# A decoder block in five parts of 1, 2, 2, 2 and 1 token blocks instead of four parts of two

## The chip, the cores and the metric

The kernel runs on one core of a Trainium2 chip. The metric is the device time of one execution in microseconds (us); all arithmetic is fp32. Engines are named as the profile names them: PE is TensorE (PEld its weight loads), DVE is VectorE, ACT is ScalarE, POOL is GpSimd, SP is SyncE.

## What is computed

The reference is one decoder block over 1024 tokens of width 1024, with 16 meta tokens ahead of them. Two token mixers read the same input, a gated linear recurrence (8 heads, chunks of 16 tokens) and latent attention (16 heads). They are merged by sigmoid gates and one output projection, and a layer norm follows. Then each token picks 128 experts (8 heads, the 16 best of a product of two key sets) out of 16384, and each expert is one row of a table `u` and one row of a table `v`.

```
ya = hgrn2_branch(hq, hf, hi, hg, ...) @ w_proj_hgrn
yb = mla_branch(cq, ckv, kr, ...) @ w_proj_mla
mixed = (sigmoid(ga) * ya + sigmoid(gb) * yb) @ w_out
h = layer_norm(ALPHA * h + mixed)
...
s_top, i_top = top_k(s, 16)                  # per head, for both halves of the query
best, sel = top_k(s_top[0] + s_top[1], 16)   # over 16 x 16 sums
u = take(u_table, experts)                   # (tokens, 128 experts, 1024)
act = gelu(einsum('tkd,td->tk', u, h)) * softmax(best)
h = layer_norm(ALPHA * h + einsum('tk,tkd->td', act, take(v_table, experts)))
```

The recurrence carries a state from token to token and the attention is causal, so the tokens are worked through in order.

## The kernel before

The 1024 tokens are 8 blocks of 128, and a **part** is two blocks (`TOK` = 256 tokens, `NB` = 2, `PARTS` = 4). Each part goes through five stages in turn, and at the end of each stage `end_stage` makes PE, DVE, ACT and SP wait for one another:

- *hgrn*: the recurrence. `head` is called for 8 heads; each head has four weight tiles of 512 KB (F, G, Q, I), each with one buffer, and projects the whole part with them (`project`). A chain of `NPAIR` = 8 steps follows, one per 32 tokens: PE makes a product (`St`), DVE adds it to the state (L1353), PE uses the state (`inter`). The projections of the next head are put between the steps.
- *latent*: seven projections with the compressed queries and keys.
- *attend*: for each of 16 heads, `jobs_of` lists the projections: rotated queries and queries of the part ("qr", "qn"), then keys and values ("kn", "v") **of all tokens so far, made anew in every part**. They are laid into the 8 slots of the two **items** (a head with one block of queries) of the head before. An item is scores, softmax, transposes of the probabilities, and values.
- *mix*: 8 output tiles, for each four products, 40 matmuls over 2.5 MB of weights, each weight with one buffer.
- *norm*: the output projection (4 MB of weights), the layer norm, and transposes of its result.

Beside the stages of a part run the experts of the part before, in three pieces. `rank` on DVE, with `rank_queries` and `rank_scores` on PE, picks the experts; it runs in the hgrn stage of the next part, head by head. Then come the **steps** q, of which each block has 128: POOL gathers with one indirect DMA a row of `u` for each of 128 tokens (512 KB), DVE takes the dot products (L1074), and 136 steps later (`LAG`) POOL gathers the 128 rows of `v` of one token, which PE adds up (`v_token`, four narrow products side by side in the array). Two rings of 6 buffers hold the gathered rows.

The order of stage work and expert steps is written out by hand. Each engine calls `until(goal(part, stage, x))` between its pieces of stage work, which does the expert steps up to the number that `goal` works out from a table: the steps that a part does beside hgrn, latent, attend, mix and norm.

```
QUOTA = {1: (44, 10, 140, 48, 14), 2: (44, 10, 142, 46, 14), 3: (44, 10, 146, 44, 12), 4: (48,)}
SPARE = 12
```

An engine that comes to such a place waits there until the gathered rows are in. Part 0 has no experts beside it. After the last part comes the **tail**: the ranking of the last part, with 48 steps beside it, and the steps that are left, up to 1160 (1024 + 136). At its start goal is 3 × 256 - 12 = 756.

## Time and profile before

| | |
|---|---|
| median of 3 runs | 5052.49 us (5047.84 to 5056.99) |
| the profiled execution | 5078.66 us, its span 5076.9 us |
| granted TensorE clock over the span | 0.882 |
| PE busy | 4230.3 us (83%), 19476 records |
| DVE busy | 2543.2 us (50%) |
| POOL busy | 2269.8 us (45%) |
| software DMA queue (the gathers) | 1073.87 MB |
| hardware queue of SP (weights) | 286.15 MB |

All times of the trace are from the one profiled execution. A busy share of PE is not PE at its peak, since ends of matmuls are modelled. An fp32 matmul of the program leaves two records in the trace: the mix stage issues 8 × 40 = 320 matmuls in a part, and 640 records stand there.

### The profile page before, as it was taken

The page shows a single profiled execution, that of the slowest core. Times are in us where ns is not written, and L with a number is a line of the kernel's source. Part 1 is how long each engine was busy: PE and PEld are TensorE (multiplying, and loading weights), DVE is VectorE, ACT ScalarE, POOL GpSimd, SP SyncE. Part 2 cuts the span into 40 slices and gives each one's busy share as a digit, 9 for nine tenths or more (in the row PEclk, how much of TensorE's full clock was granted, in tenths as well). Part 3 has the DMA queues.
Part 4 walks back from the last instruction along what each step waited for, and adds up shares of the span by engine and source line. Part 5 has one row for each costly group of instructions (what it writes and reads, how often), then busy time and mean ns, then how long its engine had stood idle before and what let it go on. Part 6 is the DMA issues. An engine that isn't in the chain of part 4 may idle for free.

```text
span 5076.9 us, 51986 instructions
## 1 busy us (share of the span) xinstructions
PE 4230.3 (83%) x19476; PEld 2594.7 (51%) x19476; DVE 2543.2 (50%) x6173; ACT 665.3 (13%) x1420; POOL 2269.8 (45%) x2052
## 2 busy tenths in 40 slices
PE   8988988878978888899989888899989755666676
PEld 6876867755446576555556576555547431000000
DVE  2522027877533488644533488655543386444420
ACT  0112011112100111111200111122210010000000
POOL 0000001135755323567655322466655345777765
PEclk9989998889999899999889899999999876566689
DMA  4311434468999766889889866788889777999998
GB/s 144 117 42 42 139 140 158 132 223 267 335 342 366 284 216 233 293 319 335 296 312 369 298 215 215 272 310 316 298 305 360 274 246 274 372 395 402 409 374 338
DMA packets 370761, 1367.54 MB, mean 269 GB/s; under 512 B 41296, under 2 KB 45648, under 8 KB 363600
## 3 DMA queue, kind: packets, MB, share of 16 engines
q0 software_dynamic: 294912, 1073.87, 58.1%
q1 hardware_dynamic: 74448, 286.15, 15.8%
q10 hardware_dynamic: 1152, 4.19, 0.2%
q8 instruction: 157, 2.57, 0.2%
q14 instruction: 92, 0.75, 0.0%
HBM read 1359.85 MB, written 4.19 MB: 269 GB/s over the span
## 4 chain that ended last, share of the span: by engine, by line
PE 51%; DVE 16%; POOL 13%; DMA 12%; issue 7%; ACT 2%; DVEq 0%; PEldq 0%; PEld 0%; SPq 0%; ACTq 0%; POOLq 0%
PE PS L434 50%; DMA ARENA<-in_v,ARENA 10%; POOL ARENA L1582 7%; POOL ARENA L1572 7%; DVE ARENA L1074 3%; ACT ARENA L809 1%; PE PS L725 1%; DVE ARENA L1369 1%; DMA ARENA<-in_wout 1%; DVE ARENA L1254 1%; DVE ARENA L1313 1%; DVE ARENA L1259 1%; DVE ARENA L1218 1%; DVE ARENA L1246 1%; DVE ARENA L1472 1%
## 5 line engine op out<-in xcount | busy, mean ns | idle before, releaser
L434 PE MATMUL PS<-ARENA 128*128 128x256 f32 (+7 forms) x15184 | 3459.8, 464 | 748.7 <-DMA ARENA<-in_v,ARENA 437.1
L434 PEld LDWEIGHTS PS<-ARENA 128*128 128x128 f32 (+3 forms) x15184 | 2057.0, 177 | 2017.1 <-DMA ARENA<-in_v,ARENA 1000.7
L1572 POOL DMA_INDIRECT ARENA<-in_u,ARENA x1024 | 1161.8, 1135 | 2310.8 <-DVE ARENA L1074 1238.3
L1074 DVE CUSTOM_DVE_ANT_0 ARENA<-ARENA 128x1024 f32<-128x1024 f32 x1024 | 1224.5, 1219 | 362.0 <-DMA ARENA<-in_u,ARENA 361.1
L1582 POOL DMA_INDIRECT ARENA<-in_v,ARENA x1024 | 1107.8, 1082 | 477.0 <-issue 244.3
L809 ACT ACTIVATE ARENA<-PS 128x256 f32<-128x256 f32 (+6 forms) x608 | 261.1, 442 | 2678.2 <-PE PS L434 2675.4
L1472 DVE TENSOR_REDUCE ARENA<-PS 128x1 f32<-128x144 f32 (+7 forms) x128 | 99.2, 775 | 639.2 <-PE PS L434 639.0
L434 PE MATMUL PS<-ARENA,ckvn 128*128 128x128 f32 (+1 forms) x1536 | 203.3, 281 | 9.9 <-ACT ARENA L969 9.2
L434 PE MATMUL PS<-krT,ARENA 64*128 64x512 f32 (+3 forms) x448 | 199.4, 525 | 0.0
L434 PE MATMUL PS<-ckvn,ARENA 128*128 128x512 f32 (+2 forms) x512 | 181.8, 476 | 7.0 <-ACT ARENA L809 5.9
L434 PEld LDWEIGHTS PS<-ARENA,ckvn 128*128 128x128 f32 (+1 forms) x1536 | 173.3, 179 | 21.5 <-ACT ARENA L969 11.5
L809 ACT ACTIVATE ARENA<-PS,ARENA 128x144 f32<-128x144 f32 (+7 forms) x128 | 96.5, 754 | 642.5 <-DVE ARENA L1474 642.5
L1501 DVE TENSOR_TENSOR ARENA<-PS,ARENA 128x256 f32<-128x256 f32 x32 | 13.6, 425 | 307.9 <-PE PS L434 307.9
L809 ACT ACT_TABLE_LOAD x106 | 136.0, 1283 | 106.0 <-PE PS L434 103.0
L1353 DVE SCALAR_TENSOR_TENSOR ARENA<-ARENA,PS 128x128 f32<-128x128 f32 x192 | 66.6, 347 | 155.1 <-PE PS L434 154.6
L434 PEld LDWEIGHTS PS<-krT,ARENA 64*128 64x128 f32 x448 | 68.9, 193 | 115.7 <-issue 110.3
L1505 DVE TENSOR_TENSOR ARENA<-PS,ARENA 128x256 f32<-128x256 f32 x32 | 13.6, 425 | 222.1 <-PE PS L434 222.1
L725 PEld LDWEIGHTS PS<-C,ARENA 128*128 128x128 f32 (+1 forms) x704 | 78.9, 137 | 86.6 <-issue 74.5
L725 PE MATMUL PS<-C,ARENA 128*128 128x128 f32 (+1 forms) x704 | 120.5, 288 | 0.0
L434 PEld LDWEIGHTS PS<-ckvn,ARENA 128*128 128x128 f32 x512 | 84.4, 194 | 53.1 <-issue 32.9
L1096 DVE BATCH_NORM_STATS2 ARENA<-ARENA 128x6 f32<-128x512 f32 x16 | 10.3, 684 | 193.7 <-ACT ARENA L809 193.7
L809 ACT ACTIVATE ARENA<-ARENA 128x32 f32<-128x32 f32 (+3 forms) x64 | 24.1, 377 | 546.1 <-DVE ARENA L1083 283.0
(147 smaller groups left out, 1937.4 us busy)
## 6 DMA issues: line engine op xcount, KB each, us to landing
ARENA<-in_whg SPq DMA_DIRECT2D x144, 512.0 KB, 4.7
ARENA<-in_wmix SPq DMA_DIRECT2D x96, 512.0 KB, 6.2
ARENA<-in_wmix SPq DMA_DIRECT2D x32, 1024.0 KB, 6.2
ARENA<-in_wpq SPq DMA_DIRECT2D x64, 512.0 KB, 4.8
ARENA<-in_wh SPq DMA_DIRECT2D x64, 448.0 KB, 5.2
ARENA<-in_wout SPq DMA_DIRECT2D x8, 2048.0 KB, 10.9
ARENA<-in_u,ARENA POOLq DMA_INDIRECT x1024, 6.3
ARENA<-in_v,ARENA POOLq DMA_INDIRECT x1024, 6.4
```

Source lines behind the costliest of these rows:

```text
L434: return pe.matmul(out, lhsT, rhs, start=start, stop=stop, skip_group_check=True)
L725: last = pe.transpose(wide(bk)[0:r, cols(s)], PR[n % 2][:, P * t:P * t + r], ident)
L809: return act.activation(out, in_, func, **kw).then_inc(sem[done], 1)
L1074: dve.tensor_tensor_reduce(UR[slot], UR[slot], HB2[B // NB % 2][:, B % NB, :], 1.0, 0.0, ALU.mult, ALU.add, GA[B % 2][:, k:k + 1]).then_in ...
L1218: yield from wave(lambda s: dve.max_index(tI(s)[:, 8:16], tV(s)[:, 8:16], S(s)), 2 * NB, 5, "dv", B1)
L1246: tt(OH.rearrange("p (n r) -> p n r", r=TOP), bsf.rearrange("p b j z -> p (b j z)").unsqueeze(2).to_broadcast([P, NB * TOP * 2, TOP]), C[: ...
L1254: last = tt(oh[:, b], oh[:, b], tif[:, b].unsqueeze(1).to_broadcast([P, TOP, 2, TOP]), ALU.mult)
L1259: dve.tensor_reduce(osum.rearrange("p b j z -> p (b j z)"), OH.rearrange("p (n r) -> p n r", r=TOP), AX, ALU.add).then_inc(sem["dvc"], 1)
L1353: stt(Spp[(p + 1) % 2] if p < NPAIR - 1 else S_all[:, h, :], Spp[p % 2] if p else S_all[:, h, :], Dp[:, p:p + 1], bank(3 if p % 2 == 0 els ...
L1472: dve.reduce_max(smx[:, i:i + 1], PS[:, 0:nk], AX).then_inc(sem["mx"], 1)
L1572: pool.indirect_dma_start(UR[n % NU], None, a["u"], bass.IndirectOffsetOnAxis(ap=EIDX2[part % 2][:, B % NB, k:k + 1], axis=0)).then_inc(go ...
L1582: pool.indirect_dma_start(VR[T % NV], None, a["v"], bass.IndirectOffsetOnAxis(ap=VIDX2[part % 2][:, B % NB, t:t + 1], axis=0)).then_inc(go ...
```

## The change

`BLOCKS = (1, 2, 2, 2, 1)` replaces the four parts of two blocks. What was a constant (tokens, blocks, pairs of a part, first block) comes from `sizes(part)`; buffers keep the size of two blocks, and a part with one block uses their first half, so that its projections have 128 columns instead of 256 and its recurrence four steps per head instead of 8. The quotas are new, the slots of the attention's projections in a one-block part are 4 instead of 8 (the values in the last one), and between two steps of the recurrence PE and DVE put twice as much other work in such a part.

```diff
-TOK = 256
-PARTS = SEQ // TOK
-NB = TOK // P
+BLOCKS = (1, 2, 2, 2, 1)
+PARTS = len(BLOCKS)
+FIRST = [sum(BLOCKS[:i]) for i in range(PARTS + 1)]
+PART = [i for i, n in enumerate(BLOCKS) for _ in range(n)]
+PLACE = [b for n in BLOCKS for b in range(n)]
...
-QUOTA = {1: (44, 10, 140, 48, 14), 2: (44, 10, 142, 46, 14), 3: (44, 10, 146, 44, 12), 4: (48,)}
+QUOTA = {1: (44, 6, 56, 16, 6), 2: (44, 10, 144, 44, 14), 3: (44, 10, 146, 44, 12), 4: (44, 8, 120, 24, 10), 5: (54,)}
 SPARE = 12
...
-    return TOK * (part - 1) - SPARE + sum(QUOTA[part][:n]) + int(x * QUOTA[part][n])
+    return sum(sum(QUOTA[i]) for i in range(1, part)) - SPARE + sum(QUOTA[part][:n]) + int(x * QUOTA[part][n])
+
+def sizes(part):
+
+    n = BLOCKS[part]
+    return n, n * P, n * P // PAIR, FIRST[part]
...
-            nk, nfull = META + TOK * (part + 1), NB * (part + 1)
+            nk, nfull = META + P * FIRST[part + 1], FIRST[part + 1]
...
-            return [(what, arg, i * 8 // len(out)) for i, (what, arg) in enumerate(out)]
+            if BLOCKS[part] == 1:
+                early = sum(what in ("qr", "qn", "kn") for what, _ in out)
+                return [(what, arg, i * 3 // early if i < early else 3) for i, (what, arg) in enumerate(out)]
+            return [(what, arg, i * 4 * BLOCKS[part] // len(out)) for i, (what, arg) in enumerate(out)]
...
-                                last = mm(bank(b), w[:, kt, :], XT[:, kt, :], kt == 0, kt == KD - 1)
+                                last = mm(bank(b), w[:, kt, :], XT[:, kt, 0:TOK], kt == 0, kt == KD - 1)
...
-                        for _ in range(4 if part else 2):
+                        for _ in range((32 if part else 16) // NPAIR):
                             next(more, None)
...
-                        next(following_gates, None)
-                        rank_on(5)
-                        until(goal(part, "hgrn", (h + (p + 1) / 10) / HG))
+                        for _ in range(MAXPAIR // NPAIR):
+                            next(following_gates, None)
+                        rank_on(40 // NPAIR)
+                        until(goal(part, "hgrn", (h + 0.8 * (p + 1) / NPAIR) / HG))
```

The rest of the diff passes these sizes on. Three places show what stands in the program now. In them ARENA is the memory in which nearly all tiles lie, PS is the accumulator, and a shape is that of one output.

**PE, hgrn stage of the last part, two steps of the recurrence** (128x128 first: `St`; then projections; 128x32: the use of the state). Before:

```order
L434 MATMUL PS<-ARENA 128x128
L434 MATMUL PS<-ARENA 128x256 x4
L434 MATMUL PS<-ARENA 128x32
L434 MATMUL PS<-ARENA 128x128
L434 MATMUL PS<-ARENA 128x256 x4
```

and in the change (the 128x256 are the ranking's queries, which are of the two blocks of part 3; the 20 ahead of the state's use are narrow projections with the products of the head):

```order
L465 MATMUL PS<-ARENA 128x128 x20
L465 MATMUL PS<-ARENA,S_all 128x32
L465 MATMUL PS<-ARENA 32x512 x4
L465 MATMUL PS<-ARENA 128x128
L465 MATMUL PS<-ARENA 128x256 x8
L465 MATMUL PS<-ARENA 128x32
```

Each step holds 8 other matmuls instead of 4, and there are 4 steps instead of 8. Over the whole program, PE's list has 11163 matmuls instead of 10166: 2415 of 256 columns instead of 3220, and 4994 of 128x128 instead of 3256.

**DVE, the same stage, from one step of the recurrence to the next** (1353/1418 is the state, 1074/1121 an expert's dot product, 1214 to 1218 and 1265 to 1269 the ranking, 1290, 1355 and 1358 the next head's gates). Before:

```order
L1353 SCALAR_TENSOR_TENSOR ARENA<-ARENA,PS 128x128
L1290 TENSOR_SCALAR ARENA<-ARENA,small 128x256
L1215 MAX_INDEX ARENA<-ARENA 128x8
L1216 MATCH_REPLACE ARENA<-ARENA 128x128 x4
L1353 SCALAR_TENSOR_TENSOR ARENA<-ARENA,PS 128x128
```

and in the change:

```order
L1418 SCALAR_TENSOR_TENSOR ARENA<-ARENA,PS 128x128
L1355 TENSOR_SCALAR ARENA<-ARENA,small 128x128
L1358 TENSOR_TENSOR ARENA<-ARENA,C 128x128
L1266 MAX_INDEX ARENA<-ARENA 128x8
L1267 MATCH_REPLACE ARENA<-ARENA 128x128 x4
L1268 MAX ARENA<-ARENA 128x8 x4
L1269 MAX_INDEX ARENA<-ARENA 128x8
L1121 ISA ARENA<-ARENA 128x1024
L1121 ISA ARENA 128x1
L1143 BN_STATS ARENA<-ARENA 128x6 x2
L1145 BN_AGGR ARENA<-ARENA 128x2
L1418 SCALAR_TENSOR_TENSOR ARENA<-ARENA,PS 128x128
```

Ten pieces of the ranking of two blocks stand between two states instead of five, and the gates' rows are half as wide.

**PE, attend stage of the last part, the projections and values at the end of an item** (`PS<-ckvn,ARENA 128x512` are keys, `PS<-ARENA,ckvn 128x128` values, 32x512 an expert's `v` rows, and the first 128x512 and krT rows behind them the next item's scores). Before, between the items of one head:

```order
L434 MATMUL PS<-ARENA,ckvn 128x128 x8
L725 MATMUL PS<-C,ARENA 128x128 x4
L434 MATMUL PS<-ARENA,ckvn 128x128 x8
L434 MATMUL PS<-ARENA 32x512 x4
L725 MATMUL PS<-C,ARENA 128x128 x3
L725 MATMUL PS<-C,ARENA 16x128
```

and in the change:

```order
L465 MATMUL PS<-ARENA 128x128 x5
L465 MATMUL PS<-ARENA,ckvn 128x128 x16
L465 MATMUL PS<-ckvn,ARENA 128x16 x2
L465 MATMUL PS<-ARENA,ckvn 16x128 x2
L465 MATMUL PS<-ARENA 32x512 x4
L465 MATMUL PS<-ARENA 128x512
L465 MATMUL PS<-krT,ARENA 128x512
```

The two value jobs and the job of the last 16 keys stand one behind the other, just ahead of the scores.

## Rows read from the trace of the kernel before

**Rows 1.** The page: busy time by engine, then PE in 40 slices.
```profile
PE 4230.3 (83%) x19476; PEld 2594.7 (51%) x19476; DVE 2543.2 (50%) x6173; ACT 665.3 (13%) x1420; POOL 2269.8 (45%) x2052
...
PE   8988988878978888899989888899989755666676
```
**Rows 2.** Windows: parts 0 to 3 and the tail.
```profile
core 0: us, PE busy (x) PEld busy (x) DVE busy (x) ACT busy (x) POOL busy (x), PEclk, DMA share, GB/s
0.00:717.50 717.50, 634.00 (x3095) 507.39 (x3095) 187.74 (x495) 102.10 (x273) 0.20 (x4) 0.93 0.31 104
717.50:1710.10 992.60, 851.47 (x3997) 595.94 (x3997) 593.64 (x1483) 145.57 (x323) 419.11 (x360) 0.91 0.73 258
1710.10:2857.20 1147.10, 1018.96 (x4958) 659.59 (x4958) 634.03 (x1557) 179.90 (x359) 597.99 (x513) 0.92 0.82 296
2857.20:4031.40 1174.20, 1063.32 (x5438) 696.19 (x5438) 654.67 (x1541) 197.88 (x391) 569.90 (x512) 0.95 0.80 286
4031.40:5076.90 1045.50, 662.59 (x1989) 135.61 (x1989) 473.12 (x1097) 39.85 (x74) 682.62 (x665) 0.70 0.91 347
```
**Rows 3.** Windows of single stages: hgrn, attend, mix and norm of part 0.
```profile
66.50:266.40 199.90, 188.39 (x1048) 162.10 (x1045) 104.83 (x233) 33.85 (x55) 0.00 (x0) 0.95 0.33 114
...
309.00:523.00 214.00, 182.67 (x880) 131.29 (x879) 49.87 (x184) 47.91 (x177) 0.00 (x0) 0.93 0.14 44
523.00:668.00 145.00, 139.93 (x640) 122.68 (x640) 10.20 (x24) 7.42 (x18) 0.00 (x0) 0.98 0.48 152
668.00:717.50 49.50, 32.76 (x81) 15.30 (x81) 10.01 (x20) 6.42 (x11) 0.00 (x0) 0.83 0.43 170
```
**Rows 4.** Windows: hgrn and attend of part 1, attend of part 2.
```profile
717.50:1037.50 320.00, 272.61 (x1345) 232.03 (x1345) 241.13 (x748) 53.65 (x85) 39.84 (x37) 0.86 0.44 148
...
1073.00:1446.90 373.90, 325.83 (x1571) 193.75 (x1570) 231.39 (x477) 69.68 (x195) 240.63 (x197) 0.95 0.86 299
...
2076.00:2601.30 525.30, 477.20 (x2315) 258.60 (x2315) 255.83 (x524) 100.65 (x223) 366.47 (x296) 0.93 0.87 311
```
**Rows 5.** Windows: hgrn, attend, mix and norm of part 3.
```profile
2857.20:3187.90 330.70, 290.01 (x1529) 232.04 (x1529) 260.99 (x783) 56.95 (x92) 88.95 (x89) 0.90 0.66 230
...
3224.00:3786.00 562.00, 528.38 (x2815) 296.80 (x2811) 280.69 (x516) 118.65 (x255) 347.15 (x303) 0.99 0.85 298
3786.00:3967.90 181.90, 167.03 (x808) 125.40 (x808) 55.98 (x104) 9.97 (x22) 88.20 (x80) 0.98 0.93 358
3967.90:4031.40 63.50, 43.24 (x128) 16.52 (x128) 24.02 (x44) 6.42 (x11) 27.40 (x25) 0.82 0.72 262
```
**Rows 6.** Groups by line and shape in the mix stage of part 0.
```profile
L434 PE MATMUL PS<-ARENA 128*128 128x256 f32 x640 | 139.9, 382 | 4.4 <-DMA ARENA<-in_wmix 4.4
L434 PEld LDWEIGHTS PS<-ARENA 128*128 128x128 f32 x640 | 122.7, 192 | 21.6 <-issue 4.7
```
**Rows 7.** Groups by line and shape in the attend stage of part 3.
```profile
L434 PE MATMUL PS<-ARENA 128*32 128x512 f32 x604 | 91.8, 611 | 9.3 <-DMA ARENA<-in_v,ARENA 9.3
...
L434 PE MATMUL PS<-ARENA,ckvn 128*128 128x128 f32 x512 | 65.1, 280 | 9.9 <-ACT ARENA L969 9.2 <-ACT ARENA L809 0.7
L434 PE MATMUL PS<-ckvn,ARENA 128*128 128x512 f32 x128 | 63.3, 618 | 5.9 <-ACT ARENA L809 5.9
```
**Rows 8.** Windows: one head of the ranking in the tail, two blocks.
```profile
4053.31:4069.31 16.00, 11.86 (x56) 8.51 (x56) 15.35 (x66) 2.71 (x4) 0.00 (x0) 0.89 0.31 117
```
**Rows 9.** Windows of the tail: ranking, both gathers, `v` gathers alone; then POOL's `u` gathers in them.
```profile
4031.40:4230.00 198.60, 114.94 (x434) 63.85 (x435) 150.30 (x527) 16.71 (x31) 77.73 (x71) 0.72 0.70 242
4230.00:4866.60 636.60, 399.52 (x983) 50.46 (x982) 311.72 (x552) 13.00 (x24) 479.19 (x462) 0.63 0.98 380
4866.60:5076.90 210.30, 148.13 (x573) 21.30 (x573) 11.10 (x20) 10.14 (x19) 125.69 (x134) 0.92 0.90 345
...
4031.40:4230.00 198.60, 40.24 (x35) 0.72 0.70 242
4230.00:4866.60 636.60, 228.20 (x228) 0.63 0.98 380
```

More of the change, by code:

```diff
@@ L33 @@
 PAIR = 2 * CHUNK
-NPAIR = TOK // PAIR
+MAXPAIR = MAXT // PAIR
 HG = 8
@@ L315, in build_program @@
                 JOBS[part, m, "done"] = dict(made)
-            for n in range(NB * MH):
+            for n in range(BLOCKS[part] * MH):
                 ITEMS[part, n] = []
-                tiles = list(range(NB * part + n % NB + 2))
+                tiles = list(range(FIRST[part] + n % BLOCKS[part] + 2))
                 for c in range(0, len(tiles), 4):
@@ L339, in in_item @@
         def in_item(part, n, k):
-            return goal(part, "attend", (n + k / 4) / (NB * MH))
+            return goal(part, "attend", (n + k / 4) / (BLOCKS[part] * MH))
         @block.sync
@@ L532, in v_indices, with bank @@
                 pe.wait_ge(sem["eidx"], PH * (part + 1))
-                for b in range(NB):
-                    last = pe.transpose(bank(4)[:, cols(b)], EF[:, b, :], ident)
+                for b in range(BLOCKS[part]):
+                    last = pe.transpose(wide(4)[:, cols(b)], EF[:, b, :], ident)
                 last.then_inc(sem["vt"], 1)
             for part in range(PARTS):
+                NB, TOK, NPAIR, first = sizes(part)
+                def bank(i):
+                    return bank_of(i, TOK)
                 def project(g, name):
@@ L701, in scores @@
                     q = qr[m // 2 % 2]
-                    pe.wait_ge(sem["exp"], NB * MH * part + n)
+                    pe.wait_ge(sem["exp"], MH * first + n)
                     for x in (6, 2):
@@ L784, in _ @@
                 for b in range(NB):
-                    pe.wait_ge(sem["n8"], NB * part + b + 1)
+                    pe.wait_ge(sem["n8"], first + b + 1)
                     for kt in range(KD):
@@ L878, in softmax, with bank @@
                 act.wait_ge(sem["dvc"], H * DVC)
-                run(ge, gd, ACT.Exp, "gex")
+                nb = BLOCKS[H // PH]
+                run(ge[:, 0:nb], gd[:, 0:nb], ACT.Exp, "gex")
             for part in range(PARTS):
+                NB, TOK, NPAIR, first = sizes(part)
+                def bank(i):
+                    return bank_of(i, TOK)
                 def forget(g):
@@ L1036, in _ @@
                 for b in range(NB):
-                    n = NB * part + b
+                    n = first + b
                     act.wait_ge(sem["n2"], n + 1)
@@ L1045, in _ @@
                 for b in range(NB):
-                    act.wait_ge(sem["hT"], NB * part + b + 1)
+                    act.wait_ge(sem["hT"], first + b + 1)
                     for j in range(2):
@@ L1272, in take_indices, with bank @@
                 dve.wait_ge(sem["vt"], part + 1)
-                dve.tensor_copy(VIDX2[part % 2], bank(4).rearrange("p (b t) -> p b t", b=NB)).then_inc(sem["vidx"], 1)
+                nb = BLOCKS[part]
+                dve.tensor_copy(VIDX2[part % 2][:, 0:nb], wide(4)[:, 0:nb * P].rearrange("p (b t) -> p b t", b=nb)
+                                ).then_inc(sem["vidx"], 1)
             for part in range(PARTS):
+                NB, TOK, NPAIR, first = sizes(part)
+                def bank(i):
+                    return bank_of(i, TOK)
+                sg, sg2, f, fs, eb, est, ebi, qd16, ki, ks16, qd32, ks32, _, ksT, sc, t2, y1, _, std, rs = (
+                    x[:, 0:TOK] for x in heads)
+                fm, Dp = fmw[:, 0:TOK + 1], Dpw[:, 0:NPAIR]
+                crs_, cstd_, kta_, ktb_, qra_, qrb_, sga_, sgb_, mm1_, mm2_ = (
+                    x[:, 0:TOK] for x in (crs, cstd, kta, ktb, qra, qrb, sga, sgb, mm1, mm2))
+                ends = halves(eb)[:, :, :, CHUNK - 1:CHUNK]
+                NOTSTART, END = C[:, C_NS:C_NS + TOK], C[:, C_END:C_END + TOK]
                 ranks = rank(part - 1) if part else iter(())
@@ L1385, in _ @@
                 end_stage(dve, 5 * part)
-                t0 = META + TOK * part
+                t0 = META + P * first
                 busy[0] = part > 0
@@ L1467, in _ @@
                     if n < NB * MH:
-                        N = NB * MH * part + n
+                        N = MH * first + n
                         i = n % 2
```

369 lines of the change are left out of this document (196 added, 173 removed).

## The prediction

> **What bounds the kernel now.** I read the page first, then windows cut at the barriers between stages, then groups by shape for prices. PE is busy 83% of the span, at 0.8 to 0.9 in the slices up to the 31st and at 0.5 to 0.7 in the last nine [rows 1]. The windows say why: in parts 0 to 3 PE is busy 634.0 + 851.5 + 1019.0 + 1063.3 = 3568 of 4031 us (88 to 91% in each) while DMA has room (shares 0.31 to 0.82), so these parts are bound by PE. The tail is not: PE 662.6 of 1045.5 us, DMA share 0.91 [rows 2], and 0.98 in its middle, where 228 steps take 636.6 us, 2.79 us a step [rows 9]. The two ends are where something is idle: part 0 has no gathers, the tail has no stage work. The change shortens both ends and pays in PE work in the middle.
>
> **Prices, from the nearest rows.**
> - A record of 256 columns costs PE 139.9 / 640 = 0.219 us [rows 6].
> - One of 128 columns costs 65.1 / 512 = 0.127 us; these are the value projections, each with a weight tile of its own, as the narrow projections will be [rows 7]. So halving the columns takes off 42%, not 50%. Lower bound 0.110, half of 0.219. Upper bound 0.192, the duration of one weight load [rows 6], if such loads did not overlap. I take 0.127, the only row with this shape.
> - Keys and values of one block for one head: (63.3 + 65.1) / (8 × 16) = 1.00 us [rows 7].
> - An expert step costs PE 4 × 91.8 / 604 = 0.61 us [rows 7], DVE 1.3 us (311.7 us for 228 steps with a little else, see [rows 9]), and DMA two gathers, 1.05 MB.
> - Ranking two blocks for one head costs DVE 15.35 us [rows 8]; one block about 9.
>
> The Trainium skill (TensorE: Matmul & The Clock Gate, LDWEIGHTS) has a weight load take its column count over 1.2, in ns, whatever the contraction: 107 ns for 128 columns. By that page the floor of a narrow record would be 0.107 us and the added PE work about 70 us less (1738 more 128x128 matmuls, two records each, 0.02 us each), which leaves the forecast on the same side.
>
> **The PE work that is added**, outside the tail. Narrow projections: without the ranking a part has 664 (192 for F, G, Q, 56 latent, 320 mix, 96 queries), so two one-block parts in place of a two-block part cost 2 × 1328 × 0.127 - 1328 × 0.219 = 46 us. Keys and values are made anew for 1 + 3 + 5 + 7 + 8 = 24 blocks instead of 2 + 4 + 6 + 8 = 20: 4 × 16 × 1.00 = 64 us. One more ranking (part 0's) stands beside stages, 256 × 0.127 = 33 us. And 834 steps instead of 756 are done before the tail: 78 × 0.61 = 47 us. Sum 190 us, where PE is the bound.
>
> **Part by part.**
>
> *Part 0*, one block, nothing beside it. Meta tokens 66.5 as before. hgrn: 384 wide records become narrow (-35), 128 of the I projection's 256 go (-16), about half of the remaining 71 us goes (-36), and the waits nearly stay (the recurrence has half the steps, but less beside each): 199.9 - 87, plus 11 for thinner cover, makes 124. Latent 32 of 42.6 (266.40 to 309.00 between the windows of [rows 3]). Attend [rows 3]: PE 182.7 falls to 94 (queries 42 to 24, keys and values 32 to 16, items half of 109), with 20 us of waits 114, of 214. Mix 640 × 0.127 = 81 plus waits for weights, 88 of 145.0; its 21 MB then want 240 GB/s with nothing else on the queues. Norm 34 of 49.5. Sum 458 instead of 717.5.
>
> *Part 1*, blocks 1 and 2. It is the old part 0 (651 us after the meta tokens) with a one-block ranking and 128 dot products. Ranking added 120 us to hgrn between parts 0 and 1 [rows 3, 4]; for one block I take 72, so hgrn 272. Latent 33. Attend has one key block more than the old part 0: between 214.0 and 373.9 less 49 for its `v` steps and their waits, 275. Mix 150, norm 58. Sum 788.
>
> *Part 2*, blocks 3 and 4: the old parts 1 and 2 enclose it. hgrn 325, latent 36, attend 479 (between 373.9 plus the `v` work that it lacked, 433, and 525.3), mix 188, norm 67: 1095.
>
> *Part 3*, blocks 5 and 6, between old parts 2 and 3: attend 545, the rest as before: 1163. Parts 1 to 3 together are 3046.
>
> *Part 4*, block 7, with 206 steps and the ranking of two blocks beside it. Its PE work [rows 5]: hgrn 290 - 35 - 16 - 41 = 198, latent 30, attend 24 + 128 (keys and values of all 8 blocks, the same as for two query blocks) + 10 + half of the items 131 + 120 × 0.61 = 366, mix 81 + 15 = 96, norm 22: 712. But here PE is less the bound than anywhere. In hgrn DVE has 7 × 15.35 for the ranking, 44 × 1.3 for dot products and some 60 of narrow gates, about 225, more than PE's 198, and both alternate: each step of the recurrence has PE wait until DVE has done ten pieces of ranking. Old part 3 took 1.14 times its larger busy time (330.7 for 290.0); I take 280, between 1.14 and 1.33 times 225. Attend: two value jobs and the last keys' job stand back to back ahead of the scores, through one accumulator bank, so each waits for a copy; 3 to 4 us an item where there was 1 (33.6 us idle over 32 items [rows 5]): 430. Mix: 21 MB of weights and 24 steps, 46 MB at the 358 GB/s of [rows 5], 130. Latent 32, norm 43. Sum 915, 203 of it PE's waiting.
>
> *Tail*: 326 steps instead of 404. The ranking took 198.6 us with 35 gathers of `u`, DMA share 0.70 [rows 9]. Now one block is ranked, 72 us of DVE, with 54 steps (70 of DVE, 54 × 2.79 = 151 of DMA): about 176. Then 136 steps at 2.7, 362, and the end with `v` alone as before, 210.3. Sum 748, a gain of 297.
>
> **The sum.** 458 + 788 + 1095 + 1163 + 915 + 748 = 5167 us of span, against 5076.9. Gains at the ends 260 + 297 = 557; parts 1 to 4 take 3961 where parts 1 to 3 took 3313.9, 647 more. With 1.8 us around the span, and this execution being 5078.66 where the median of three is 5052.49 (a factor of 0.9948), the forecast is **5142 us**, 1.8% slower. A difference of 0.2%, 10 us, is about what a measurement can tell.
>
> **Rivals.**
> - **The last part stays bound by PE (faster).** If hgrn, attend and mix of part 4 overlap as well as old part 3's, its 712 us of PE work take 712 / 0.906 = 786 us instead of 915, the span is 5038, the time 5013. For it: each two-block part held 88 to 91% with ranking beside it; the slots of values were placed for one block. Against it: DVE's 225 us over PE's 198 in hgrn. It decides in part 4: under about 825 us the kernel is faster than before. Chance 0.18 for this side.
> - **About no change**: part 4 at 825 give or take 10, or narrow records at 0.110, which take off 59 us, with parts 2 and 3 each 15 us better. 0.07.
> - **Narrow records cost a full weight load.** At 0.192 the one-block parts pay 1328 × 0.065 = 86 us each, some of it under DVE's work in part 4: 146 more, 5287. For it: the loads of [rows 6] do not overlap one another (122.7 us for 640). Against it: those of [rows 7] must have, or 512 would not fit into 65.1 us. 0.07.
> - **The gathers fall behind in part 4 and the tail**, so that mix and attend there wait for rows at each `until`: 206 steps with 66 MB of weights are 282 MB, 308 GB/s over 915 us, under the 358 of [rows 5] but over that part's mean of 286 [rows 2]. If it ran at 286, part 4 would take 986: 5213. 0.08.
>
> **How the numbers follow.** The forecast itself has 0.60, give or take 50 us. The range 5030 to 5240 leaves out the far half of the first rival and all of the third. Faster 0.18, same 0.07, slower 0.75.
>
> **What would show it.** In the changed profile: the first `u` gather near 550 us; barriers of parts near 458, 1246, 2341, 3504 and 4419; PE records about 21470; narrow mix records near 0.127 us in part 0, with 80 to 95 us for that stage; part 4's hgrn near 280 us with PE under 75% busy and waiting for DVE; the tail near 750 us. A part 4 under 825 us, or a mix stage in part 0 over 120 us, would make the forecast wrong in its size or sign.

## The result, and the profile after

The changed kernel takes **5154.73 us** (median of 4 runs, 5150.52 to 5170.97) against 5054.74 us of the kernel before in the same session: ratio 1.022, 95% interval 1.0197 to 1.0243, 2.2% slower. The forecast was 5142 us. The windows below are of one execution of each kernel. That of the changed kernel (5154.72 us) is at its median, that of the kernel before (5078.66 us) is 24 us above its own, so the windows show 76 of the 100 us.

First the page of the changed kernel: busy time by engine, PE's 40 slices and the granted clock's, beside [rows 1].

```profile
PE 4269.9 (83%) x21470; PEld 2730.3 (53%) x21470; DVE 2579.4 (50%) x6513; ACT 746.7 (14%) x1621; POOL 2297.1 (45%) x2052
...
PE   8988888898888888989889998977788876566667
...
PEclk8799989998889998989999999988899988766689
```

PE has 2000 more records and 40 us more busy time. The slices of the tail are fewer, but a dip to 7 stands at the 27th to 29th, which hold the hgrn of the last part.

Windows of parts 0 to 4 and of the tail of the changed kernel (columns as in [rows 2]):

```profile
0.00:445.00 445.00, 380.10 (x2438) 330.80 (x2438) 108.69 (x374) 76.23 (x220) 0.20 (x4) 0.86 0.49 164
445.00:1175.80 730.80, 638.21 (x3196) 499.80 (x3196) 386.94 (x1015) 125.31 (x299) 138.33 (x121) 0.95 0.53 180
1175.80:2300.40 1124.60, 983.49 (x4750) 642.10 (x4750) 617.55 (x1534) 170.25 (x354) 583.09 (x496) 0.90 0.81 292
2300.40:3434.00 1133.60, 1023.59 (x5118) 663.75 (x5118) 645.50 (x1557) 186.48 (x359) 596.46 (x513) 0.95 0.83 299
3434.00:4370.80 936.80, 754.64 (x4334) 497.33 (x4334) 501.47 (x1311) 158.44 (x325) 458.00 (x412) 0.91 0.83 302
4370.80:5152.90 782.10, 489.85 (x1635) 96.56 (x1635) 319.26 (x722) 29.98 (x64) 520.99 (x509) 0.73 0.94 358
```

Against [rows 2]: part 0 is 272.5 us shorter and the tail 263.4, together 535.9. Parts 1 to 4 take 3925.8 us where parts 1 to 3 took 3313.9, 611.9 more. The span grew by 76.0 us. The same difference by PE's state: in the parts between, PE is busy 466 us more (3399.9 against 2933.8) and idle 146 us more; at the two ends it is busy 427 us less (part 0 254, tail 173) and idle 109 us less. So between these two executions 40 us is more busy time of PE and 36 us more waiting. The split is rough: in parts 0 to 3 of a run of the kernel before with only the order on DVE changed (the last run below), PE is busy 3538 us, where it is 3568 here. Part 4 alone has 182 us in which PE is idle, 19% of it, where the old part 3 had 9%.

Windows of hgrn, attend and mix of part 4 (the latent stage, 31.6 us, lies between the first two), beside [rows 5]:

```profile
3434.00:3705.40 271.40, 208.56 (x1217) 166.25 (x1217) 221.72 (x751) 52.79 (x92) 91.15 (x89) 0.84 0.78 279
3737.00:4214.60 477.60, 404.34 (x2165) 222.80 (x2164) 207.33 (x378) 90.88 (x199) 292.05 (x252) 0.96 0.83 298
4214.60:4322.20 107.60, 91.76 (x712) 78.97 (x712) 26.41 (x58) 5.71 (x17) 40.17 (x39) 0.94 0.98 385
```

In hgrn DVE (221.7 us) is busier than PE (208.6), and neither fills the stage. Waits of PE in it (engine, tile and line waited at, what released it: total us, times, longest):

```profile
PE PS L465 <- issue: 25.4, 7, 5.2
PE PS L465 <- DVE ARENA L1409: 23.9, 8, 4.4
```

L1409 is DVE's masked copy of a head's products, at the start of the head: once per head PE stands until DVE has come to it. The "issue" waits (one of 0.3 us, six of 3.2 to 5.2) stand just ahead of it, before the head's first products; the timeline has DVE at the last pieces of a head's ranking there. At the steps of the recurrence themselves it is DVE that waits for PE, and no wait of PE for DVE's state is recorded. DVE's longest wait in the same window:

```profile
DVE ARENA L1418 <- PE PS L465: 31.6, 17, 5.1
```

Groups by shape in the mix stage of part 0, beside [rows 6], and PE's three largest of the attend stage of part 4, beside [rows 7]:

```profile
L465 PE MATMUL PS<-ARENA 128*128 128x128 f32 x640 | 73.7, 279 | 4.5 <-DMA ARENA<-in_wmix 4.5
L465 PEld LDWEIGHTS PS<-ARENA 128*128 128x128 f32 x640 | 73.3, 195 | 5.0 <-issue 4.6 <-DMA ARENA<-in_wmix 0.4
```

```profile
L465 PE MATMUL PS<-ARENA 128*32 128x512 f32 x504 | 91.4, 631 | 27.3 <-DMA ARENA<-in_v,ARENA 27.1
L465 PE MATMUL PS<-ARENA,ckvn 128*128 128x128 f32 x512 | 69.1, 291 | 11.7 <-ACT ARENA L1016 11.0 <-ACT ARENA L847 0.7
L465 PE MATMUL PS<-ckvn,ARENA 128*128 128x512 f32 x128 | 63.8, 622 | 10.9 <-ACT ARENA L847 10.9
```

A narrow record costs 73.7 / 640 = 0.115 us, although one of its loads lasts 0.195: the loads overlap. In attend PE waits 27.1 us for `v` rows, 22.0 for ACT's copies at L1016 (the back-to-back value jobs), and a `v` step costs it 4 x 91.4 / 504 = 0.725 us where it was 0.61.

The tail in the three windows of [rows 9]:

```profile
4370.80:4545.00 174.20, 95.56 (x435) 45.62 (x436) 108.85 (x350) 9.97 (x26) 94.04 (x82) 0.72 0.83 300
4545.00:4942.00 397.00, 243.72 (x625) 29.31 (x624) 197.53 (x351) 9.88 (x19) 300.05 (x293) 0.64 0.99 387
4942.00:5152.90 210.90, 150.57 (x577) 21.63 (x577) 12.88 (x22) 10.13 (x19) 126.90 (x136) 0.92 0.91 351
```

The middle holds 145 `u` gathers, 2.74 us each, and the ranking 41.

### The profile page after: what moved, and what is told of

Same layout as the page of the kernel before. It is cut to its first block, busy times and chain, and to the rows that moved or that the text cites. A ratio compares the mean times of both kernels' runs of the same rounds, so it can differ in the third digit from the quotient of the medians.

```text
span 5152.9 us, 57100 instructions
## 1 busy us (share of the span) xinstructions
PE 4269.9 (83%) x21470; PEld 2730.3 (53%) x21470; DVE 2579.4 (50%) x6513; ACT 746.7 (14%) x1621; POOL 2297.1 (45%) x2052
## 4 chain that ended last, share of the span: by engine, by line
PE 49%; DVE 16%; DMA 13%; POOL 12%; issue 6%; ACT 2%; DVEq 1%; PEldq 0%; SPq 0%; ACTq 0%; PEld 0%; POOLq 0%
PE PS L465 48%; DMA ARENA<-in_v,ARENA 9%; POOL ARENA L1638 6%; POOL ARENA L1648 6%; DVE ARENA L1121 3%; DMA ARENA<-in_wmix 1%; ACT ARENA L847 1%; DVE ARENA L1435 1%; DMA ARENA<-in_wout 1%; DMA ARENA<-in_whg 1%; PE PS L763 1%; DVE ARENA L1538 1%; DVE ARENA L1305 1%; DVE ARENA L1310 1%; DVE ARENA L1269 1%
## 5 line engine op out<-in xcount | busy, mean ns | idle before, releaser
L465 PE MATMUL PS<-ARENA 128*128 128x128 f32 (+6 forms) x16752 | 3442.5, 434 | 757.5 <-DMA ARENA<-in_v,ARENA 388.9
L465 PEld LDWEIGHTS PS<-ARENA 128*128 128x128 f32 (+3 forms) x16752 | 2152.1, 182 | 1892.8 <-DMA ARENA<-in_v,ARENA 847.8
L1638 POOL DMA_INDIRECT ARENA<-in_u,ARENA x1024 | 1184.1, 1156 | 2349.0 <-DVE ARENA L1121 1561.6
L847 ACT ACTIVATE ARENA<-PS 128x256 f32<-128x256 f32 (+5 forms) x725 | 286.4, 407 | 2627.8 <-PE PS L465 2624.1
L465 PE MATMUL PS<-ARENA,ckvn 128*128 128x128 f32 (+1 forms) x1856 | 246.1, 281 | 12.0 <-ACT ARENA L1016 11.0
L465 PEld LDWEIGHTS PS<-ARENA,ckvn 128*128 128x128 f32 (+1 forms) x1856 | 210.4, 178 | 31.8 <-ACT ARENA L1016 14.2
L465 PE MATMUL PS<-ckvn,ARENA 128*128 128x512 f32 (+3 forms) x576 | 208.2, 484 | 22.3 <-ACT ARENA L1016 11.0
L1567 DVE TENSOR_TENSOR ARENA<-PS,ARENA 128x256 f32<-128x256 f32 (+1 forms) x40 | 14.8, 371 | 304.9 <-PE PS L465 304.9
L1571 DVE TENSOR_TENSOR ARENA<-PS,ARENA 128x256 f32<-128x256 f32 (+1 forms) x40 | 14.8, 371 | 221.3 <-PE PS L465 221.3
L1522 DVE COPY ARENA<-PS 128x256 f32<-128x256 f32 (+3 forms) x88 | 42.4, 482 | 107.5 <-PE PS L763 107.4
```

What stands on the lines that cost most here:

```text
L465: return pe.matmul(out, lhsT, rhs, start=start, stop=stop, skip_group_check=True)
L847: return act.activation(out, in_, func, **kw).then_inc(sem[done], 1)
L1638: pool.indirect_dma_start(UR[n % NU], None, a["u"], bass.IndirectOffsetOnAxis(ap=EIDX2[part % 2][:, PLACE[B], k:k + 1], axis=0)).then_inc( ...
```

## The experiments

*Cover* is the stage work beside which expert steps are hidden. Theory A is the prediction's: the middle pays in PE work and in cover that gets thinner. Theory B: what counts is how many expert steps stand beside a one-block part, since there the gathers, not PE, set the end. Later ones are named where they come up. "Part n" and "tail" are windows of the profiled execution of each run. Equal work differs between executions: the changed kernel's tail took 781 to 799 us in four of them, the tail of the kernel before 1017 to 1046 in three.

### One end at a time

Only the front is split:

```diff
-BLOCKS = (1, 2, 2, 2, 1)
+BLOCKS = (1, 1, 2, 2, 2)
...
+QUOTA = {1: (44, 6, 56, 16, 6), 2: (40, 6, 60, 16, 6), 3: (44, 10, 142, 46, 14), 4: (44, 10, 146, 44, 12), 5: (48,)}
```

> Parts of 1, 1, 2, 2 and 2 blocks: the front half of the change without its tail (756 steps are done when the tail begins, as before). Theory A, that what the change gives at the two ends is eaten by TensorE's work and by lost cover in the middle: parts about 445, 480, 930, 1147 and 1174 us and the tail as before, 1045, together 5221 of span, so 5195 us; the earlier start of the experts alone gives nothing. Theory B, that the loss sits in the last part because it has one block beside the experts of two: here the last part has two, so 5055 us or less.

Measured: 5087.48 us, ratio 1.0072 (1.005 to 1.0095). Windows of its parts 0 to 2 and tail:

```profile
0.00:443.82 443.82, 373.64 (x2438) 323.81 (x2438) 108.73 (x374) 76.20 (x220) 0.20 (x4) 0.87 0.48 164
443.82:913.42 469.60, 373.23 (x2491) 322.92 (x2491) 307.85 (x893) 96.17 (x246) 137.13 (x121) 0.90 0.78 279
913.42:1759.90 846.48, 762.96 (x3964) 549.99 (x3964) 410.44 (x1043) 143.05 (x323) 250.69 (x239) 0.95 0.65 229
...
4073.05:5090.20 1017.15, 649.29 (x1989) 134.98 (x1989) 472.93 (x1097) 39.89 (x74) 663.98 (x665) 0.73 0.92 356
```

The three parts take 1759.9 us where parts 0 and 1 took 1710.1 [rows 2], 50 more. The front alone already loses 0.7%. Neither theory had it: A said 5195 us, B 5055 or less. The part that I had put at 930 us has 128 steps beside it, not 256, and takes 846.

Only the end is split:

```diff
-BLOCKS = (1, 2, 2, 2, 1)
+BLOCKS = (2, 2, 2, 1, 1)
...
+QUOTA = {1: (44, 10, 140, 48, 14), 2: (44, 10, 142, 46, 14), 3: (44, 8, 156, 36, 12), 4: (36, 6, 62, 16, 8), 5: (48,)}
```

> Parts of 2, 2, 2, 1 and 1 blocks: the tail half alone, with the front of the kernel before. Theory A: parts 717, 992, 1147, about 880 (one block beside 256 steps) and 750 (one block beside 128 steps, and the ranking of one block), tail about 610 (276 steps): 5094 of span, 5070 us, within 0.5% of before. Theory B: two one-block parts stand beside experts, each with the waits of the changed kernel's last part (182 us of TensorE idle), so 5200 us or more.

Measured: 5333.65 us, ratio 1.0568 (1.0528 to 1.0608), on B's side and far beyond its 5200. The window of its part 3, one block with 256 steps beside it, and PE's largest wait in the latent and attend stages there:

```profile
2828.08:3879.73 1051.65, 814.73 (x4270) 498.38 (x4270) 556.87 (x1419) 150.48 (x306) 591.50 (x513) 0.84 0.87 322
```

```profile
PE PS L465 <- DMA ARENA<-in_v,ARENA: 108.7, 63, 4.5
```

PE is idle 237 of 1052 us, and 109 of those it waits for `v` rows. That time is waiting, and not added PE work.

### The prices of PE work

Every projection of the kernel before, except the ranking's, is made as two of 128 columns; so that the same share of them stands between two steps of the recurrence, PE takes six pieces of other work there instead of four:

```diff
-                                last = mm(bank(b), w[:, kt, :], XT[:, kt, :], kt == 0, kt == KD - 1)
+                                last = mm(bank(b)[:, cols(i)], w[:, kt, :], XT[:, kt, cols(i)], kt == 0, kt == KD - 1)
...
+            def halves_of(out, w, x, n=KD):
+                for i in range(NB):
+                    last = product(out[:, P * i:P * i + P], w, lambda kt: x(kt)[:, P * i:P * i + P], n)
+                return last
```

> The kernel before with four parts of two blocks, but every projection of 256 columns except the ranking's is done as two of 128, each with its own weight load, as the one-block parts must. It prices a narrow record. At 0.127 us (the row that the prediction took) 4 x 1328 x 0.035 = 186 us more, at 0.115 (mix stage of part 0 in the changed kernel) 58 us more, at a full weight load of 0.192 some 870 us more.

Measured: 5115.18 us, ratio 1.0132 (1.009 to 1.0174), some 65 us (45 to 88 by the interval). The mix stage of its part 0:

```profile
527.30:678.22 150.92, 145.97 (x1280) 145.80 (x1280) 10.18 (x24) 7.41 (x17) 0.00 (x0) 0.97 0.46 147
```

145.97 / 1280 = 0.114 us a record, and twice as many cost 6 us more than the wide ones [rows 3]. Four parts so treated should cost 4 x 1328 x (2 x 0.115 - 0.219) = 58 us. The change makes one part's worth narrow, about 15 us.

The changed kernel with the last part making keys and values only for its last four blocks (the first four are left out of its attention's new work; old contents are used):

```diff
-            out += [("kn", (c, min(512, nk - c))) for c in range(0, nk - META, 512) if nk - c > META]
-            out += [("v", (j, min(4, nfull - j), 0)) for j in range(0, nfull, 4)]
+            old = 4 if part == PARTS - 1 else 0
+            out += [("kn", (c, min(512, nk - c))) for c in range(P * old, nk - META, 512) if nk - c > META]
+            out += [("v", (j, min(4, nfull - j), 0)) for j in range(old, nfull, 4)]
```

> The changed kernel, but its last part leaves out the projection of keys and values of the first four blocks (they stay what the part before left in the buffers, so the attention of the last block is computed with wrong ones): 4 blocks x 16 heads, exactly as much as the fifth part adds over the whole kernel. Theory A: 64 us less (55 to 75), all in the attend stage of the last part. Theory B, that this stage is bound by its waits (gathers, copies, the chain of an item): under 20 us less.

Measured: 5114.96 us, ratio 1.0127 (1.0092 to 1.0162), 40 us under the changed kernel, between the two theories. The latent and attend stages of its last part took 469.4 us instead of 509.2, so the 40 us are there. By the rows above, 256 value records and 64 key records of PE work are gone: 34.6 + 31.9 = 66.5 us. The group of `v` steps in that stage:

```profile
L466 PE MATMUL PS<-ARENA 128*32 128x512 f32 x504 | 105.9, 638 | 50.9 <-DMA ARENA<-in_v,ARENA 50.9
```

The wait for `v` rows went from 27.1 to 50.9 us, and the same 504 records took 105.9 instead of 91.4. With less PE work, PE waits more for rows, and more than a third of the work taken away was not given back: something about the gathers is nearly the limit there too.

### The price of a step

The changed kernel with other numbers of steps beside its last part (206 in the change), 128 and 256:

```diff
-QUOTA = {..., 4: (44, 8, 120, 24, 10), 5: (54,)}
+QUOTA = {..., 4: (34, 6, 64, 16, 8), 5: (48,)}
+QUOTA = {..., 4: (44, 8, 156, 36, 12), 5: (48,)}
```

> The changed kernel with 128 expert steps beside its last part instead of 206, so that its tail begins at step 756, as before the change. Prices a step beside a one-block part. Theory A (a step costs TensorE's 0.61 us there): last part 937 - 48 = 889 us, tail 782 + 78 x 2.7 = 993, together 5316 of span, about 5295 us. Theory B (the gathers bind the last part, so a step costs there nearly what it costs in the tail): last part about 770 as in the run with parts 2, 2, 2, 1, 1, together about 5197 of span, 5175 us.

> The changed kernel with all 256 steps beside its last part, tail from step 884. Tail about 663 us in both theories (measured with parts 2, 2, 2, 1, 1). Theory A: last part 937 + 31 = 968, 5065 of span, about 5045 us, no slower than before the change. Theory B: last part about 1050, 5147 of span, 5150 us or more, nothing gained over the changed kernel.

Measured: with 128 steps 5276.61 us, ratio 1.0426 (1.0386 to 1.0466); with 256 5195.36 us, ratio 1.0271 (1.0245 to 1.0297). Part 4 and tail of the first, then of the second:

```profile
3454.62:4289.74 835.12, 680.92 (x4013) 482.79 (x4013) 405.20 (x1144) 154.41 (x317) 274.15 (x254) 0.91 0.67 239
4289.74:5306.30 1016.56, 637.90 (x1956) 116.23 (x1956) 420.89 (x889) 36.38 (x74) 698.79 (x668) 0.69 0.94 357
```

```profile
3422.87:4519.16 1096.29, 842.85 (x4542) 529.73 (x4542) 559.34 (x1411) 161.08 (x330) 574.39 (x513) 0.86 0.84 306
4519.16:5193.70 674.54, 414.68 (x1427) 92.68 (x1427) 257.59 (x622) 27.55 (x59) 428.42 (x409) 0.73 0.90 336
```

With 128 steps the total is near A's 5295, but by two misses that cancel: the part is 54 us shorter than A's 889, the tail 24 longer than its 993. With 256 steps B holds (5150 or more), and the part is 46 us beyond its 1050. As many steps moved as from 206 to 256, now beside the last two-block part: the kernel before with 50 steps of part 3 left to the tail (206 instead of 256):

```diff
-QUOTA = {..., 3: (44, 10, 146, 44, 12), 4: (48,)}
+QUOTA = {..., 3: (44, 8, 114, 32, 8), 4: (98,)}
```

> The kernel before with 50 of its steps moved from part 3 into the tail (206 beside part 3 instead of 256, 454 in the tail instead of 404): the changed kernel's number of steps beside its last part, without narrow parts. It prices a step beside the last two-block part against one in the tail. Theory A (beside a two-block part a step costs PE's 0.61 us plus little): part 3 falls by 50 x 0.61 to 50 x 0.9, 30 to 45 us, to about 1135, the tail grows by 50 x 2.8 = 140, to 1160 to 1185; the kernel is 90 to 110 us slower, about 5150. Theory B (in a two-block part too a step costs about what it did beyond 206 in the last one-block part, 3.2 us): part 3 falls by 100 us or more, the kernel is within 50 us of before.

Measured: 5134.5 us, ratio 1.016 (1.0131 to 1.019), about 81 us more. Part 3 and tail:

```profile
2847.77:3975.79 1128.02, 1027.57 (x5230) 692.79 (x5230) 597.25 (x1441) 195.18 (x386) 437.55 (x409) 0.95 0.70 250
3975.79:5128.70 1152.91, 719.19 (x2197) 140.04 (x2197) 529.29 (x1197) 42.51 (x79) 794.88 (x769) 0.71 0.94 360
```

Part 3 as A had it, 46.2 us off for 50 steps; the tail grew by 107.4, less than the 140 expected. Together:

| steps moved | a step costs in the part | in the tail |
|---|---|---|
| beside a two-block part, 206 to 256 | 46.2 / 50 = 0.92 us | 107.4 / 50 = 2.15 us |
| beside a one-block part, 128 to 206 | 101.7 / 78 = 1.30 us | 234.5 / 78 = 3.01 us |
| beside a one-block part, 206 to 256 | 159.5 / 50 = 3.19 us | 107.6 / 50 = 2.15 us |

The table is of one execution each, and a tail differs by 20 to 30 us between executions, so its last column is good to 0.3 to 0.6 us. The medians say the same of the sum: from 128 to 206 steps beside the last part the kernel gains 122 us, from 206 to 256 it loses 41. So 206 is the best of the three numbers tried; where between 128 and 256 the best lies was not measured.

The loss sits in attend. Latent and attend together took 432.3, 509.2 and 636.4 us with 70, 128 and 164 steps: 1.3 us a step, then 3.5. Hgrn hardly moved (266.8, 271.4, 268.0 us). The `v` steps of that attend with 128 and with 256 steps:

```profile
L465 PE MATMUL PS<-ARENA 128*32 128x512 f32 x272 | 42.4, 633 | 2.6 <-DMA ARENA<-in_v,ARENA 2.6
L465 PE MATMUL PS<-ARENA 128*32 128x512 f32 x640 | 134.3, 669 | 85.1 <-DMA ARENA<-in_v,ARENA 84.9
```

PE's wait for rows goes from 2.6 over 27.1 to 84.9 us, and what a `v` step costs it from 0.62 over 0.725 to 0.84.

### Bytes or order

The gathers of both kernels with rows of 512 elements instead of 1024 (the other halves of `u` and `v` rows are left out, and stay zero), first in the kernel before, then in the changed one:

```diff
-                    pool.indirect_dma_start(UR[n % NU], None, a["u"], bass.IndirectOffsetOnAxis(
+                    pool.indirect_dma_start(UR[n % NU][:, 0:D // 2], None, a["u"], bass.IndirectOffsetOnAxis(
...
-        "u": w["peer_u"],
+        "u": w["peer_u"][:, 0:D // 2],
```

> The kernel before with tables u and v of 512 columns: each gather brings half of a row, the other half of a buffer stays zero, so the experts' output is wrong; all instructions stay. It halves the gathers' bytes. Theory A (TensorE bounds the parts): parts 0 to 3 within 1% of before; only the tail gains, as far as bytes and not the issue of gathers bound it. 4900 to 5040 us.

> The changed kernel with the same half rows. Theory A: still 80 us or more above the half-row kernel before, its last part above 890 us. Theory B: the last part falls below 850 us, and the difference to the half-row kernel before is under 50 us.

Measured: 5031.68 us, ratio 0.9962 (0.9946 to 0.9979), and 5089.18 us, ratio 1.006 (1.0037 to 1.0083). The tail of the first, then part 4 of the second:

```profile
3946.75:5027.40 1080.65, 688.23 (x1989) 135.05 (x1989) 473.51 (x1097) 40.00 (x74) 757.01 (x667) 0.64 0.61 173
```

```profile
3423.75:4322.29 898.54, 734.31 (x4334) 487.47 (x4334) 500.22 (x1311) 158.44 (x325) 465.32 (x413) 0.92 0.61 195
```

The kernel before gained only 21 us, within A's range for the total, but not as A had it: parts 1 to 3 took 3234.3 us instead of 3313.9, more than the 1% allowed, and the tail grew. (Part 1 took 963 us here and 986 to 993 in four runs with whole rows.) So in the parts that I called bound by PE, bytes cost something too.

The loss of the change shrinks from 100 to 57.5 us, between the two theories. Part 4 is 38 us shorter with half the bytes, of which 14 in its mix stage, where the DMA share had been 0.98. (This profiled execution was the slowest of five, 36 us above the median.) More than half of the loss stays with half the bytes: in the attend stage PE still waits 20.7 us for `v` rows.

The last part of the change with 20 steps shifted from hgrn to attend:

```diff
-QUOTA = {..., 4: (44, 8, 120, 24, 10), 5: (54,)}
+QUOTA = {..., 4: (24, 8, 140, 24, 10), 5: (54,)}
```

> The changed kernel with 24 steps instead of 44 beside the last part's hgrn, and 140 instead of 120 beside its attend; the number of steps of the part (206) and all else stay. DVE is the busier engine in that hgrn (221.7 us of 271.4, PE 208.6), and a step costs it 1.3 us of dot product. Theory A (in hgrn of a one-block part the end is set by DVE, which alternates with PE): hgrn falls by 20 x 1.3 = 26 us to about 245, attend rises by 12 us (20 x 0.61, PE's work alone) to 26 (20 x 1.3, what a step cost in the mean of the part), 490 to 504; the part stays within -14 and 0 us of 936.8, the kernel at 5140 to 5155 us. Theory B (the gathers' pace sets what a step costs in attend, where their DMA share is already 0.83): attend rises by 20 x 2.7 to 3.2 us, 54 to 64, to 532 or more, part and kernel get 25 to 40 us longer, about 5185.

Measured: 5208.15 us, ratio 1.0309 (1.0277 to 1.034), 53 us more than the change: B, and beyond it. Windows of hgrn and attend of part 4, and PE's and POOL's waits in that attend:

```profile
3436.15:3686.14 249.99, 191.94 (x1113) 163.46 (x1113) 195.91 (x707) 52.38 (x91) 49.01 (x48) 0.83 0.62 219
3718.00:4269.20 551.20, 442.43 (x2259) 234.59 (x2259) 233.36 (x424) 90.70 (x199) 351.62 (x296) 0.93 0.83 300
```

```profile
POOL ARENA L1638 <- DVE ARENA L1121: 115.7, 18, 23.1
...
PE PS L465 <- DMA ARENA<-in_v,ARENA: 66.4, 40, 4.1
```

The same wait of POOL in that stage of the change, and in the attend stage of part 3 of the kernel before:

```profile
POOL ARENA L1638 <- DVE ARENA L1121: 95.2, 15, 20.7
```

```profile
POOL ARENA L1572 <- DVE ARENA L1074: 129.4, 38, 20.9
```

Hgrn gave back 21.4 us, 1.07 a step. Attend grew by 73.6 us, 3.7 a step: 39.3 more of waiting for `v` rows, and 38.1 more of PE busy time. Of this, 29.8 is in the `v` steps, which cost PE 0.82 us each instead of 0.725; the granted clock of the stage was 0.93 instead of 0.96. This led to **theory C**: POOL issues `u` and `v` gathers in one queue. A `u` gather waits until DVE has used the buffer, DVE waits for the scores of the next item (16 waits, 213.8 us, the longest 20.0), and meanwhile the `v` gathers behind it are not issued. A one-block part has 16 items for its 120 steps, 7.5 an item, more than the ring of 6 buffers; the two-block part has 32 items for 146, 4.6 an item. So, in the attend of the last part, DVE does a quarter of an item's steps before it waits for the scores:

```diff
+                        if NB == 1 and part:
+                            until(in_item(part, n, 1))
                         dve.wait_ge(sem["Sm"], N + 1)
```

> The changed kernel; in the attend stage of its last part DVE does the dot products of an item's first quarter (about 1.8 of its 7.5 steps) before it waits for the scores of that item, not after it. No work is added. Theory C, formed after e9 (PE waits for rows there because POOL's one queue stands at a u gather, whose buffer DVE frees only after its own wait for scores, and the v gathers stand behind it; POOL was blocked so for 95.2 us of 477.6, while issuing took it 2.9 us a step): POOL's blocked time falls by a third or more, to under 65 us, PE's wait for v rows from 27.1 to under 15 us, and its v steps from 0.725 us to about 0.65; the stage shrinks by 15 to 30 us to 448 to 463, the kernel to about 5130. Rival D (the rows come late because of the pace of the DMA queues): blocked time of POOL falls but its issues or landings slow by as much, PE's wait stays above 22 us, stage and kernel within 8 us of 477.6 and 5154.

Measured: 5137.08 us, ratio 1.0178 (1.0156 to 1.02), 18 us under the change. The window of that attend, and the two waits:

```profile
3727.10:4188.76 461.66, 398.69 (x2164) 219.05 (x2163) 209.60 (x378) 90.87 (x199) 302.58 (x251) 0.97 0.83 306
```

```profile
POOL ARENA L1640 <- DVE ARENA L1121: 63.1, 10, 19.8
...
PE PS L465 <- DMA ARENA<-in_v,ARENA: 17.2, 13, 2.9
```

POOL's time blocked by DVE fell from 95.2 to 63.1 us, PE's wait from 27.1 to 17.2, the stage from 477.6 to 461.7, though not one byte or gather was taken away. Rival D is out. C's share of the loss is shown, with two misses: PE's wait did not fall under 15 us, and the `v` step kept its 0.725. The 18 us are between medians of two sessions; by their ratios, 1.022 and 1.0178, they are 21, and the two intervals just overlap. The stage's 16 us rest on one execution of each kernel, and equal stages differ too: latent and attend of part 3 took 563 to 577 us in five runs.

The same in the attend stages of the kernel before (the condition is `if part:`):

> The kernel before, with the same move in the attend stages of its parts 1 to 3: DVE takes the first quarter of an item's dot products (about 1.1 of 4.5 steps) before its wait for the scores. Theory C: the bursts there are shorter than the ring of six buffers, so rows are seldom late (PE waited for v rows 9.3 us in part 3's attend, POOL was blocked 129 us, mostly with full rings, which costs nothing): gain 0 to 15 us over the three parts, kernel 5038 to 5053 us, unless the dot products delay DVE's maximum of the scores and with it the softmax (then up to 15 us slower). Rival D: no change, 5053 give or take 5.

Measured: 5051.28 us against 5045.54, ratio 1.0005 (0.9989 to 1.0021): no change, which C allowed and D foretold. No version that I ran with whole rows beats the kernel before.

### The attend stages side by side

| attend stage | steps an item | PE waits for `v` rows, us | a `v` step costs PE, us | POOL blocked by DVE, us |
|---|---|---|---|---|
| last part, 128 steps | 4.0 | 2.6 | 0.62 | 195.9 |
| before, part 3 (two blocks) | 4.6 | 9.3 | 0.61 | 129.4 |
| the change | 7.5 | 27.1 | 0.725 | 95.2 |
| 20 steps from hgrn to attend | 8.75 | 66.4 | 0.82 | 115.7 |
| last part, 256 steps | 9.75 | 84.9 | 0.84 | 125.9 |
| end alone split, part 3 (with its latent stage) | 9.75 | 109 | 1.00 | 81.6 |

Late rows go with the number of steps an item. They do not go with the time for which POOL is blocked: it was blocked longest where PE waited least, and least where PE waited longest. In the run without half of the keys and values too, POOL was blocked less than in the change (66.6 us) while PE waited more (50.9), at a DMA share of 0.89 instead of 0.83. So the order on POOL's queue, which the run with early dot products shows at work, is one cause of the late rows, and not all of it.

## Why the prediction was right, and where its steps missed

The sign, the size and the place (the ends win 557 by forecast and 536 measured, the middle pays more) held. That the sum is only 14 us off is in part luck: the six terms miss by 13 to 57 us, 185 in all, and cancel. By its steps, in us of span:

| | forecast | measured |
|---|---|---|
| part 0 | 458 | 445.0 |
| part 1 | 788 | 730.8 |
| part 2 | 1095 | 1124.6 |
| part 3 | 1163 | 1133.6 |
| part 4 | 915 | 936.8 |
| tail | 748 | 782.1 |
| sum | 5167 | 5152.9 |

- **The added PE work outside the tail**: 190 us by forecast, 212 between the two executions (3780 for 3568). With the narrow records at their measured price the terms give 159; the rest is not explained by them, some of it lies in `v` steps that became dearer (14 us in part 4's attend).
- **Narrow records: mis-sized.** 0.127 was taken, 0.115 measured in the changed kernel and 0.114 in the kernel before made narrow. That term of the added PE work is about 15 us, not 46. The row chosen was that of a stage with other waits in it; the lower bound, half a wide record, was nearer. The rival of a full load at 0.192 is refuted: one load lasts 0.195, but they overlap. The Trainium skill (TensorE: Matmul & The Clock Gate, LDWEIGHTS) gives a load of 128 columns about 107 ns; a load record here lasts 195 ns, and it is the spacing of the records, 115 ns, that comes near the page's figure.
- **Part 0: 13 too long.** Its mix took 78.7 us of 88 by the same record, its latent and attend 130.8 of 146, but its hgrn 134.5 of 124. That hgrn ran at a granted clock of 0.76; in four other runs with the same part 0 it took 111 to 113 us at 0.94 to 0.96, and the part 420 to 423, in three it took 129 to 135 at 0.78 to 0.81. So the 13 us depend on the execution.
- **Part 1: 57 too long.** The ranking of one block beside hgrn was put at 72 us and added 49 (248.7 for 199.9). Its attend took 249.3 of 275 forecast, its norm 49.8 of 58. **Parts 2 and 3** err by 30 each way and cancel; they are enclosed by old parts, and the interpolation was no finer than that. (In five other runs with the same part 3 it took 1139 to 1154 us.)
- **Part 4** came out 22 over, from terms that miss by more. Hgrn took 271.4 (280), with DVE busier than PE as said and PE busy 77%, not under 75%. But PE does not wait at each step of the recurrence for ten pieces of ranking, as the prediction has it: there DVE waits for PE (33 us), and PE stands twice at each change of head (23.9 and 25.4 us). That the size came near does not bear out that step. Mix 107.6 (130): its 41 MB (46 forecast) took the queues to 385 GB/s, not 358. Attend 477.6 (430): PE is busy 404 us of 366 forecast and idle 73 of 64. The step that failed is "120 × 0.61" us of PE for the steps. Waits for ACT's copies were there (22 us at the value jobs). What was not forecast is that rows come late, 27 us, and that a `v` step costs PE 0.725. A step beside this part costs 1.30 us, twice what the sum took, and 3.19 beyond 206. That is the rival of gathers that fall behind. It was argued there from mean DMA bandwidth, and given 0.08; bytes are only part of it (part 4 is 38 us shorter with half of them gone), and the order on POOL's queue another part (16 us for one quarter of an item moved).
- **Keys and values made anew**: priced at 1.00 us a block and head. The rows of the changed kernel agree (66.5 us for 64), but taking them away gave only 40, as waits took their place. What PE work adds to the sum need not come back when it is taken out, where rows are late already.
- **The tail: 34 too short.** One ranking needs 174 us as forecast (176), but only 41 `u` gathers stand in it, not 54, and the 145 left take 2.74 us each. The forecast put 362 us for 136 steps, which is 2.66 a step and not the 2.7 written beside it.
- **From span to median.** The forecast scaled by 0.9948, as the profiled execution before lay above its median. That of the changed kernel doesn't; so the sum was 14 us too long and the forecast 13 us too short.
- **The first rival (faster)** needed part 4 under 825 us. With 128 steps it takes 835, and the tail then 1017: none of the three numbers of steps gave both.

What stays open: what makes rows late beyond the order on POOL's queue; what makes the same 504 `v` records take 82 us with half rows and 91 to 106 us in the other runs, and how much of PE's idle time in part 4 would come back if POOL issued `v` gathers ahead of `u` gathers that are blocked. That was not tried, nor a ring deeper than 6.

## What to carry to other kernels

Making the first and last stage of a pipeline smaller moves its fixed work (weights, keys made anew) and its hidden work into the middle; price that hidden work at the cover that is left, since here the price of one hidden step went from 0.92 to 1.30 to 3.19 us as the cover shrank.

Blocked time of an engine is not yet a cost. POOL's busy time, its gaps between issues and its blocked time fill the attend stage of the old part 3 as well (347.2 + 76.6 + 129.4 + 11.4 = 565 of 562 us), and there a step costs 0.92 us. Moving the work that ends the block, and looking at whether the waiting engine gains, is what tells: it gave 16 us in the one-block part and nothing in the kernel before.

Count units per burst against the depth of the ring. Here 4.0 and 4.6 steps an item in 6 buffers went with 2.6 and 9.3 us of late rows, 7.5 and more with 27 to 109. That the six buffers are what draws this line is an argument: no run changed them.
